# Linear attention's value product with the mixed x as the loaded operand; its norm and gate with tokens on partitions

## The chip, the cores and the metric

The kernel runs on all eight cores of one Trainium2 chip. Each core computes 64 of the 512 tokens and needs nothing of the others. The time is the device time of the slowest core, in microseconds (us). A core has TensorE (PE, matrix products; PEld is its loading of operands), VectorE (DVE), ScalarE (ACT), GpSimd (POOL), SyncE (SP, which only issues DMAs here), and 16 DMA engines.

## What is computed

One layer of an encoder, in f32. The part that the change touches is gated linear attention (GLA) with 4 heads, keys of width 64 and values of width 128:

```python
hn = rms_norm(h, norm_mix[i])
proj = hn @ w_in[i]
gq, gk, gv, glr, gog, aq, ak, av = jnp.split(proj, SPLIT_POINTS, axis=-1)
...
o = o_intra + o_inter
o = o * lax.rsqrt(jnp.mean(o * o, axis=-1, keepdims=True) + RMS_EPS) * head_norm.astype(f32)
o = o.transpose(0, 2, 3, 1, 4).reshape(b, s, GLA_V_W)
return (o * jax.nn.silu(out_gate.astype(f32))).astype(out_gate.dtype)
...
h = h + jnp.concatenate([o_gla, o_att], axis=-1) @ w_out[i]
h = h + peer_ffn(rms_norm(h, norm_ffn[i]), peer_wq[i], peer_subkeys[i], peer_u[i], peer_v[i])
```

Beside it stand band attention with 8 heads of width 64, the output projection, and peer_ffn: each token finds 8 x 16 experts among 16384 by the best scores against two sets of keys, gathers their rows of u and v, and adds them up, weighted. A gated embedding and a last norm end it.

## The kernel before

**Tiling.** Everything lies with 128 rows on partitions (P). A core sees up to 512 tokens (NT = 4 tiles of 128) and owns the last 64 (CHUNK). The width of 1024 is ND = 8 tiles. Weights come in 28 units of 128 x 8 x 256 (1 MB each, raw[n]), loaded in a fixed order by SP, each when its place in SBUF is free.

**Linear attention.** The scores of all 4 heads against the own 64 tokens (gla_scores_t, AT) aren't multiplied by values, since the values of all tokens are never formed. mix_x(d) (L613) multiplies tile d of the raw x by the scores: 4 products of 256 columns (4 heads x 64 tokens). ACT (even d) and DVE (odd d) copy the result to SBUF as AXG[:, d, head, token] (gla_mixed_x_t, L917 and L1177). mixed_values(d) (L624) then multiplies it by the value weights of each head; over the 8 values of d they add up in one bank, gla_o, with the 128 value columns of a head on partitions and 64 tokens in each of four blocks of columns. In f32 one such product is two records of matmul in the trace, and a transpose is one. The two alternate: mix_x(d), then mixed_values(d - 2); the last two come after the loop, the very last between the transposes of the attention probabilities (L642).

**Gate and norm.** The output gate comes out of halves("og0") and halves("og1") (L514): x of the own tokens is loaded, 64 columns wide, once for the upper and once for the lower half of the array, and 128 columns of weights stream through each half. ACT copies each to SBUF (L837), two transposes (L524) turn it to value columns on partitions, DVE multiplies by rstd of the tokens (L1170), ACT takes the Silu (L913). ACT squares gla_o (L923); a product with ones (L660) adds up the squares over the partitions; ACT takes the root (L938), DVE the reciprocal of 128 x 256 (L1188), multiplies gla_o by it (L1191) and then by head_norm and the gate (L1194) into MT, the input of the output projection.

**Order.** Each engine's program is one list, written out by hand, with waits on semaphores. On TensorE: og0, og1, mix_x(0), the two folds, the rounds of mix_x and mixed_values, transposes of probabilities, their product with the values (L654), L660, then the output projection (L514 again): first the attention half for all four units of weights (64 records), then the GLA half. Then come the queries of the experts, the key scores (L702), and products that fill the time until gathered rows are in. DVE picks the best experts, POOL issues one gather of 1 MB for each of 64 (L474; the last ones in parts), in a ring of 6 buffers. For each, DVE takes the product with x (L1308), ACT the Gelu (L977), DVE a diagonal (L1313), TensorE adds the row (L774).

**Banks.** A class, Banks, gives each result one of eight banks of PSUM in turn, from a list of names (early, late), and the waits for "full" and "read" by it. None in the list passes one bank over.

## Time and profile before

| | us |
|---|---|
| median of 3 runs (lowest to highest) | 360.65 (359.74 to 361.29) |
| the profiled execution | 360.63 |
| its slowest core, first to last instruction (span) | 358.9 |
| the other cores | 352.3 to 356.7 |
| TensorE busy | 298.3 (83% of the span) |
| VectorE busy | 207.0 (58%) |
| ScalarE busy | 88.1 (25%) |
| GpSimd busy | 101.0 (28%) |

The profile shows one execution on its slowest core; what lies between 358.9 and 360.63 is outside its first and last instruction. In the page's picture of the span a digit is the busy share of a fortieth of it, in tenths. Matmuls overlap, and a record's own length is longer than the distance to the next one, so the rate of a block is read from the start of one block to the start of the next. PEclk is the clock that TensorE was granted, 1.00 being 2.4 GHz and 0.5 being 1.2 GHz.

### The profile page before, as it was taken

What the parts mean: (1) busy time and instruction counts of PE and PEld (TensorE: products, weight loads), DVE (VectorE), ACT (ScalarE), POOL (GpSimd) and SP (SyncE); (2) the same over time, 40 slices, a digit from 0 to 9 for tenths busy, and PEclk for the clock granted to TensorE, in tenths of its full rate; (3) what the DMA queues carried; (4) which work ended last, traced back from release to release, by engine and by line L of the source; (5) the groups of instructions that cost most, each with busy time, mean ns of one, the idle gap of its engine ahead of it and who ended that gap; (6) DMA issues with size and microseconds to landing.
All of it is one profiled execution on the core that took longest, in us unless ns stands there. A gap on an engine that the chain in (4) does not pass through costs nothing.

```text
span 358.9 us, 4671 instructions; the slowest of 8 cores (352.3 to 358.9 us)
## 1 busy us (share of the span) xinstructions
PE 298.3 (83%) x1679; PEld 198.1 (55%) x1679; DVE 207.0 (58%) x633; ACT 88.1 (25%) x192; POOL 101.0 (28%) x114
## 2 busy tenths in 40 slices
PE   4999999999999999967678965779956966665794
PEld 3888889989999898522235721226612322222273
DVE  2761365896115276559875578855488855545515
ACT  2664328525103142110400102100104000000063
POOL 3860000810000023432343333442342432224004
PEclk9899999999999999998989999899998899999898
DMA  7999799964999939999999999999999999999400
GB/s 189 293 317 333 224 306 320 334 251 142 286 323 332 371 120 307 309 331 339 337 342 341 337 344 340 334 305 331 332 338 338 331 350 330 328 333 328 173 2 29
DMA packets 17254, 104.52 MB, mean 291 GB/s; under 512 B 2256, under 2 KB 3408, under 8 KB 5968
## 3 DMA queue, kind: packets, MB, share of 16 engines
q0 software_dynamic: 9504, 67.11, 55.6%
q1 hardware_dynamic: 7728, 37.12, 31.9%
q8 instruction: 13, 0.21, 0.3%
q14 instruction: 9, 0.07, 0.1%
HBM read 103.96 MB, written 0.26 MB: 290 GB/s over the span
## 4 chain that ended last, share of the span: by engine, by line
PE 47%; DMA 31%; DVE 16%; ACT 3%; issue 2%; DVEq 0%; POOLq 0%; ACTq 0%
DMA expert_row<-uv,expert 29%; PE bank L541 10%; PE bank L514 7%; PE bank L774 7%; DVE expert_row L1308 6%; PE bank L613 4%; DVE diag L1313 2%; PE bank L502 2%; PE bank L503 2%; PE bank L504 2%; PE bank L723 2%; PE bank L624 2%; DMA gains_x_t_first_weights<-first 2%; DVE hit L1286 2%; ACT gelu L977 1%
## 5 line engine op out<-in xcount | busy, mean ns | idle before, releaser
L774 PE MATMUL bank<-expert_row,diag 128*128 128x512 f32 x256 | 131.8, 648 | 50.3 <-DVE diag L1313 50.1
L774 PEld LDWEIGHTS bank<-expert_row,diag 128*128 128x128 f32 x256 | 47.0, 201 | 126.4 <-issue 125.8
L474 POOL DMA_INDIRECT expert_row<-uv,expert x62 | 68.0, 1096 | 129.2 <-PE bank L774 108.4
L1308 DVE SCALAR_TENSOR_TENSOR expert_row<-expert_row,xf 128x1024 f32<-128x1024 f32 x64 | 78.3, 1223 | 42.0 <-DMA expert_row<-uv,expert 41.7
L977 ACT ACTIVATE gelu<-acts 128x1 f32<-128x1 f32 x64 | 13.0, 203 | 166.4 <-DVE expert_row L1308 166.3
L1313 DVE TENSOR_SCALAR diag<-dup,gelu,gate 128x128 f32<-128x128 f32 x64 | 27.1, 424 | 26.8 <-ACT gelu L977 25.7
L723 PEld LDWEIGHTS bank<-h_gained_t,w_raw 128*128 128x128 f32 x192 | 22.9, 192 | 3.8 <-issue 3.8
L723 PE MATMUL bank<-h_gained_t,w_raw 128*128 128x64 f32 x192 | 22.6, 272 | 0.0
L502 PE MATMUL bank<-w_high,xg_t_high 128*128 128x256 f32 x64 | 18.4, 288 | 0.0
L503 PE MATMUL bank<-w_low,xg_t_high 128*128 128x256 f32 x64 | 18.1, 283 | 0.0
L504 PE MATMUL bank<-w_high,xg_t_low 128*128 128x256 f32 x64 | 18.1, 283 | 0.0
L452 POOL TENSOR_SCALAR bias<-valid,bias_far 128x320 f32<-128x320 f32 x4 | 5.4, 1354 | 40.7 <-DMA bias<-bias_near 40.7
L541 PE MATMUL bank<-xg_t_high,first_high 128*128 128x512 f32 x48 | 13.6, 422 | 3.4 <-DVE first_high L1032 3.4
L613 PE MATMUL bank<-gla_scores_t,x_rows 128*128 128x256 f32 x64 | 15.3, 385 | 0.0
L458 POOL COPY x_own_t<-x_own_t_in 128x512 f32<-128x512 f32 x1 | 0.6, 608 | 47.9 <-PE bank L514 47.9
L541 PEld LDWEIGHTS bank<-xg_t_high,first_high 128*128 128x128 f32 x48 | 9.7, 205 | 6.0 <-DVE first_high L1032 4.0
L1286 DVE SCALAR_TENSOR_TENSOR hit<-iota,pos_f,cand_experts 128x50 f32<-128x50 f32 x63 | 12.8, 268 | 0.3
L541 PE MATMUL bank<-xg_t_high,first_low 128*128 128x512 f32 x48 | 12.4, 395 | 0.0
L613 PEld LDWEIGHTS bank<-gla_scores_t,x_rows 128*128 128x128 f32 x64 | 11.6, 190 | 1.5 <-issue 0.2
L502 PEld LDWEIGHTS bank<-w_high,xg_t_high 128*128 128x128 f32 x64 | 12.3, 192 | 0.2 <-issue 0.2
L503 PEld LDWEIGHTS bank<-w_low,xg_t_high 128*128 128x128 f32 x64 | 12.3, 192 | 0.0
L504 PEld LDWEIGHTS bank<-w_high,xg_t_low 128*128 128x128 f32 x64 | 12.3, 191 | 0.0
(222 smaller groups left out, 402.2 us busy)
## 6 DMA issues: line engine op xcount, KB each, us to landing
w_raw<-weights SPq DMA_DIRECT2D x25, 1024.0 KB, 15.2
x_t_first_weights<-first SPq DMA_DIRECT2D x7, 640.0 KB, 12.9
x_rows<-x SPq DMA_DIRECT2D x4, 512.0 KB, 20.6
w_ple<-w_ple SPq DMA_DIRECT2D x2, 512.0 KB, 11.9
keys_t<-keys_t SPq DMA_DIRECT2D x1, 1024.0 KB, 20.4
expert_row<-uv,expert POOLq DMA_INDIRECT x62, 13.3
gains_x_t_first_weights<-first SPq DMA_DIRECT2D x1, 656.0 KB, 6.8
bias<-bias_near SPq DMA_DIRECT2D x1, 384.0 KB, 13.7
```

The source lines that it names most:

```text
L474: nc.gpsimd.indirect_dma_start(row[j % RING][:], None, ins["uv"], bass.IndirectOffsetOnAxis(ap=expert[:, j:j + 1], axis=0)).then_inc(s_row ...
L502: mm(o, XH[:, d, tok[t]], wh[s][:, d, :], start=(d == 0), stop=False)
L503: mm(o, XH[:, d, tok[t]], wl[s][:, d, :], start=False, stop=False)
L504: last = mm(o, XL[:, d, tok[t]], wh[s][:, d, :], start=False, stop=(d == ND - 1))
L514: last = mm(ps.at(name)[half * CHUNK:(half + 1) * CHUNK, 0:P], x[:, d, :], raw[n][:, d, half * P:(half + 1) * P], start=(d == first), stop ...
L541: last = mm(ps.at(name)[:], (FH if u_high else FL)[:, u, d, col], x[:, d, :], start=(d == 0 and made is s_hi0), stop=(d == ND - 1 and made ...
L613: last = mm(ps.at(("ax", d))[:, 0:UC], XR[t][:, d * P:(d + 1) * P], AT[:, :, t * CHUNK:(t + 1) * CHUNK], start=(t == 0), stop=(t == NT - 1))
L723: last = mm(ps.at(name)[:, side * CHUNK:(side + 1) * CHUNK], raw[n][:, d, side * DK:(side + 1) * DK], HT[:, d, :], start=(d == 0), stop=(d ...
L774: last = mm(acc[half][:], diag[j % DIAGS][:], row[j % RING][:, D + half * SEQ:D + (half + 1) * SEQ], start=False, stop=(j == PAIRS - 1))
L1286: ch.step(V_.scalar_tensor_tensor(out=hit[:, j % FOUND, :], in0=iota[:], scalar=posf[:, j:j + 1], in1=ce[:], op0=ALU.is_equal, op1=ALU.mul ...
L1308: V_.scalar_tensor_tensor(out=u, in0=u, scalar=1.0, in1=XF[:], op0=ALU.mult, op1=ALU.mult, accum_out=acts[:, j:j + 1]).then_inc(s_dot, 1)
L1313: V_.tensor_scalar(diag[j % DIAGS][:], dup[:], gel[:, j:j + 1], gate[:, j:j + 1], ALU.mult, ALU.mult)\
```

## The change

**Value product.** AXG[:, d, head] (64 columns) is now loaded and the 128 value weights of the head stream. Heads 0 and 2 go to the upper 64 partitions of gla_o, heads 1 and 3 to the lower 64, side by side in the array. gla_o now has tokens on partitions.

**Gate.** Silu is taken straight from the banks og0 and og1, scaled by rstd of the own tokens. That column (own_rstd) comes from one more product of one column beside the transpose of gq (dup_of[1] brings the last 64 tokens to both halves) and a copy on DVE. The copies og0 and og1 on ACT, the two transposes (og_t) and DVE's multiply go. A load of the table for Sqrt follows the Silu, where it stood behind the squares.

**Norm.** The squares are summed along the row by ACT itself, root and reciprocal are of 128 x 2, two products on DVE make gla_gated (GM), two transposes of TensorE turn it (gla_t, in the place of gla_ssq), and DVE scales it by head_norm into MT.

The core of the diff (a few indices of folds move by two, since og0 and og1 leave the list of parts):

```diff
--- before.py
+++ after.py
@@ -240,12 +240,13 @@
...
     QH = at("att_q_high", [P, HP, P], rm_at, F32R)
-    RM, w2 = own("gla_rms", [P, QK_W]), own("gate_w2", [P, QK_W])
+    GM, w2 = own("gla_gated", [P, QK_W]), own("gate_w2", [P, QK_W])
...
     gate_b, bias_far = own("gate_b", [P, NP]), own("bias_far", [P, HP])
-    head_norm = own("head_norm", [P, 1])
+    head_norm, own_rstd = own("head_norm", [P, 1]), own("own_rstd", [P, 1])
+    gla_sum, gla_rms, gla_inv = own("gla_sum", [P, NP]), own("gla_rms", [P, NP]), own("gla_inv", [P, NP])
     w_emb = [at("w_ple0", [P, D], b + 16 * KB), own("w_ple1", [P, D])]
@@ -262,16 +263,16 @@
...
     acc = bank[PSUM_RING:]
-    parts = ["gq", "aq0", "aq1", "og0", "og1"] + [f"wo{k}" for k in range(4)] + [("wq", 0, half) for half in range(2)] + \
+    parts = ["gq", "aq0", "aq1"] + [f"wo{k}" for k in range(4)] + [("wq", 0, half) for half in range(2)] + \
         [f"g{k}" for k in range(4)]
-    folds = ["gq_t", "aq0_t", "aq1_t", "og_t", "og_t"] + [f"wo{k}_t" for k in range(4)] + \
+    folds = ["gq_t", "aq0_t", "aq1_t"] + [f"wo{k}_t" for k in range(4)] + \
         [("q_t", 0, half) for half in range(2)] + [f"g{k}_t" for k in range(4)]
-    ps = Banks(nc, bank, parts)
+    ps = Banks(nc, bank, parts + ["og0", "og1", "gla_o"])
     early = ["gk0", "gk1", "ak0", "ak1", "ak2", "ak3", "rb", ("av", 0, 0), "glr", "gq", ("av", 0, 1), "z0", "z1", "aq0", "gq_t",
              ("av", 0, 2), "aq1", "aq0_t", "aq1_t", ("av", 0, 3), ("av", 1, 0), ("av", 1, 1), ("av", 1, 2), "gla_s0", "gla_s1"] + \
-        [("score", h) for h in range(HP)] + [("av", 1, 3), "gla_o", "og0", "og1", ("ax", 0), "og_t"] + \
+        [("score", h) for h in range(HP)] + [("av", 1, 3), "gla_o", "og0", "og1", ("ax", 0), None] + \
         [("ax", d) for d in range(1, 4)] + [None] + [("ax", d) for d in range(4, ND)] + [("p_t", h) for h in range(3)] + \
-        [None, ("p_t", 3), "pv0", "pv1", "gla_ssq"]
+        [None, ("p_t", 3), "pv0", "pv1", "gla_t"]
     ps.plan(early, len(bank))
@@ -300,7 +301,7 @@
...
     s_sq, s_mt, s_rb = sem("gla_squared"), sem("gla_out_steps"), sem("rstd_rows_made")
-    s_sg, s_hgt = sem("out_gate_scaled"), sem("h_gate_gained")
+    s_hgt = sem("h_gate_gained")
     s_best, s_gexp, s_gate, s_idx, s_sel = sem("best_found"), sem("gate_exp_made"), sem("gate_steps"), \
@@ -566,8 +567,10 @@
...
             halves("aq0", U_AQ[0], XG)
-            pe.wait_ge(s_const, 2)
-            fold_t("gq_t", 0).then_inc(*ps.made("gq_t"))
+            pe.wait_ge(s_const, 10)
+            pe.wait_ge(s_rstd, NT)
+            fold_t("gq_t", 0)
+            mm(ps.at("gq_t")[:, P:P + 1], dup_of[1][:], rstd[:, NT - 1:NT], start=True, stop=True).then_inc(*ps.made("gq_t"))
             rows(("av", 0, 2), U_AV, 2)
@@ -621,15 +624,14 @@
...
                 for h in range(GLA_HEADS):
-                    last = mm(ps.at("gla_o")[:, h * CHUNK:(h + 1) * CHUNK],
-                              raw[U_GV + h // 2][:, d, h % 2 * GLA_DV:(h % 2 + 1) * GLA_DV], AXG[:, d, h, :],
-                              start=(d == h == 0), stop=(d == ND - 1 and h == GLA_HEADS - 1))
-                if d == ND - 1:
-                    last.then_inc(*ps.made("gla_o"))
+                    m, half = divmod(h, 2)
+                    last = mm(ps.at("gla_o")[half * CHUNK:(half + 1) * CHUNK, m * GLA_DV:(m + 1) * GLA_DV], AXG[:, d, h, :],
+                              raw[U_GV + m][:, d, half * GLA_DV:(half + 1) * GLA_DV], start=(d == m == 0),
+                              stop=(d == ND - 1 and m == NP - 1))
+                    if d == ND - 1 and m == NP - 1:
+                        last.then_inc(*ps.made("gla_o"))
...
             mix_x(0)
-            fold_t("og_t", 3)
-            fold_t("og_t", 4, part=1, free=False).then_inc(*ps.made("og_t"))
             mix_x(1)
@@ -655,12 +657,14 @@
...
                     last.then_inc(*ps.made(f"pv{h // 2}"))
-            pe.wait_ge(s_sq, 1)
-            pe.wait_ge(*ps.is_free("gla_ssq"))
-            mm(ps.at("gla_ssq")[:, 0:UC], ones[:, 0:P], SQ[:], start=True, stop=True).then_inc(*ps.made("gla_ssq"))
+            pe.wait_ge(*ps.was_read("gla_o"))
+            pe.wait_ge(*ps.is_free("gla_t"))
+            for m in range(NP):
+                last = nc.tensor.transpose(ps.at("gla_t")[:, m * P:(m + 1) * P], GM[:, m * P:(m + 1) * P], ident[:])
+            last.then_inc(*ps.made("gla_t"))
...
             def add_t(k):
-                fold_t(f"wo{k}_t", 5 + k).then_inc(*ps.made(f"wo{k}_t"))
+                fold_t(f"wo{k}_t", 3 + k).then_inc(*ps.made(f"wo{k}_t"))
@@ -669,7 +673,7 @@
...
                     output(u, range(GLA_HEADS + 2 * k, GLA_HEADS + 2 * k + 2))
-            pe.wait_ge(s_mt, 2)
+            pe.wait_ge(*ps.was_read("gla_t"))
             for u in range(2):
@@ -907,10 +911,12 @@
...
                 A(S[:, h, :], S[:, h, :], ACT.Exp, bias=nmax[:, h:h + 1], accum_out=rsum[:, h:h + 1]).then_inc(s_p, 1)
-            halves("og0")
-            halves("og1")
-            act.wait_ge(*ps.was_read("og_t"))
-            A(SG[:], SG[:], ACT.Silu).then_inc(s_sg, 1)
+            act.wait_ge(*ps.was_read("gq_t"))
+            for m in range(NP):
+                act.wait_ge(*ps.is_full(f"og{m}"))
+                A(SG[:, m * P:(m + 1) * P], ps.at(f"og{m}")[:, 0:P], ACT.Silu, scale=own_rstd[:]).then_inc(*ps.read(f"og{m}"))
+            act.wait_ge(s_table, 1)
+            A(table_probe[:], eps[:], ACT.Sqrt).then_inc(s_table, 1)
@@ -920,9 +926,11 @@
...
             act.wait_ge(*ps.is_full("gla_o"))
-            A(SQ[:], ps.at("gla_o")[:, 0:UC], ACT.Square).then_inc(s_sq, 1)
-            act.wait_ge(s_table, 1)
-            A(table_probe[:], eps[:], ACT.Sqrt).then_inc(s_table, 1)
+            for m in range(NP):
+                A(SQ[:, m * P:(m + 1) * P], ps.at("gla_o")[:, m * P:(m + 1) * P], ACT.Square, accum_out=gla_sum[:, m:m + 1])\
+                    .then_inc(s_sq, 1)
+            act.wait_ge(s_sq, NP)
+            A(gla_rms[:], gla_sum[:], ACT.Sqrt, scale=1.0 / GLA_DV, bias=eps[:]).then_inc(s_sq, 1)
@@ -934,8 +942,6 @@
...
             attended(1)
-            act.wait_ge(*ps.is_full("gla_ssq"))
-            A(RM[:], ps.at("gla_ssq")[:, 0:UC], ACT.Sqrt, scale=1.0 / GLA_DV, bias=eps[:]).then_inc(*ps.read("gla_ssq"))
@@ -1085,7 +1091,8 @@
...
                                     scalar=GLA_DK ** -0.5, in1=RB[:, OWN:SEQ].unsqueeze(1).broadcast_to([P, NP, CHUNK]),
-                                    op0=ALU.mult, op1=ALU.mult).then_inc(*ps.read("gq_t"))
+                                    op0=ALU.mult, op1=ALU.mult)
+            V_.tensor_copy(own_rstd[:], ps.at("gq_t")[:, P:P + 1]).then_inc(*ps.read("gq_t"))
@@ -1166,12 +1173,6 @@
...
             value_rows(1, 3)
-            dve.wait_ge(*ps.is_full("og_t"))
-            V_.tensor_tensor(SG[:].rearrange("p (h t) -> p h t", h=GLA_HEADS),
-                             ps.at("og_t")[:, 0:UC].rearrange("p (h t) -> p h t", h=GLA_HEADS),
-                             RB[:, OWN:SEQ].unsqueeze(1).broadcast_to([P, GLA_HEADS, CHUNK]), ALU.mult)\
-                .then_inc(*ps.read("og_t"))
-
@@ -1183,16 +1184,20 @@
...
-
-            dve.wait_ge(*ps.was_read("gla_ssq"))
-            V_.reciprocal(RM[:], RM[:]).then_inc(s_mt, 1)
+            dve.wait_ge(s_sq, NP + 1)
+            V_.reciprocal(gla_inv[:], gla_rms[:]).then_inc(s_mt, 1)
             dve.wait_ge(s_mt, 1)
-            mixed = MT[:, 0:GLA_HEADS, :].rearrange("p h t -> p (h t)")
-            V_.tensor_tensor(mixed, ps.at("gla_o")[:, 0:UC], RM[:], ALU.mult).then_inc(*ps.read("gla_o"))
-            dve.wait_ge(*ps.was_read("gla_o"))
-            dve.wait_ge(s_sg, 1)
-            V_.scalar_tensor_tensor(out=mixed, in0=mixed, scalar=head_norm[:], in1=SG[:], op0=ALU.mult,
-                                    op1=ALU.mult).then_inc(s_mt, 1)
+            for m in range(NP):
+                dve.wait_ge(*ps.was_read(f"og{m}"))
+            for m in range(NP):
+                last = V_.scalar_tensor_tensor(out=GM[:, m * P:(m + 1) * P], in0=ps.at("gla_o")[:, m * P:(m + 1) * P],
+                                               scalar=gla_inv[:, m:m + 1], in1=SG[:, m * P:(m + 1) * P], op0=ALU.mult,
+                                               op1=ALU.mult)
+            last.then_inc(*ps.read("gla_o"))
+
+            dve.wait_ge(*ps.is_full("gla_t"))
+            V_.tensor_scalar(MT[:, 0:GLA_HEADS, :].rearrange("p h t -> p (h t)"), ps.at("gla_t")[:, 0:UC], head_norm[:], None,
+                             ALU.mult).then_inc(*ps.read("gla_t"))
...
```

TensorE, one round of mixed x and value product (before; L613 and L624 are mix_x and mixed_values):

```order
L613 MATMUL bank<-gla_scores_t,x_rows_99 128x256
L624 MATMUL bank<-gla_mixed_x_t,w_raw_113 128x64 [waits bank_free6,bank_free1,raw_loaded_9,raw_loaded_6]
L624 MATMUL bank<-gla_mixed_x_t,w_raw_113 128x64
L624 MATMUL bank<-gla_mixed_x_t,w_raw_118 128x64 x2
L613 MATMUL bank<-gla_scores_t,x_rows_96 128x256 [waits bank_free5]
```

The same place now (L616 and L628):

```order
L616 MATMUL bank<-gla_scores_t,x_rows_99 128x256
L628 MATMUL bank<-w_raw_113,gla_mixed_x_t 64x128 [waits bank_free6,bank_free1,raw_loaded_9,raw_loaded_6]
L628 MATMUL bank<-w_raw_113,gla_mixed_x_t 64x128
L628 MATMUL bank<-w_raw_118,gla_mixed_x_t 64x128 x2
L616 MATMUL bank<-gla_scores_t,x_rows_96 128x256 [waits bank_free5]
```

Number, order and waits stay; the shape goes from 128x64 to 64x128.

ACT from the exponentials of attention to the first mixed x, before:

```order
L909 ACTIVATE att_scores,att_rsum<-att_scores,att_nmax 128x512 [waits att_max] x4
L837 ACTIVATE product_160<-bank 128x128 [waits bank_full1,bank_full7]
L837 ACTIVATE product_159<-bank 128x128 [waits bank_full2,bank_full0]
L913 ACT_TABLE_LOAD
L913 ACTIVATE silu_gate<-silu_gate 128x256 [waits bank_free2]
L917 ACTIVATE gla_mixed_x_t<-bank,gains_t 128x256 [waits bank_full1]
```

And now:

```order
L913 ACTIVATE att_scores,att_rsum<-att_scores,att_nmax 128x512 [waits att_max] x4
L917 ACT_TABLE_LOAD [waits bank_full7]
L917 ACTIVATE silu_gate<-bank,own_rstd 128x128 [waits bank_free6]
L917 ACTIVATE silu_gate<-bank,own_rstd 128x128 [waits bank_full0]
L919 ACT_TABLE_LOAD
L919 ACTIVATE table_probe<-eps 128x1 [waits tables_in]
L923 ACTIVATE gla_mixed_x_t<-bank,gains_t 128x256 [waits bank_full1]
```

bank_full7 is og0. Both table loads now stand ahead of the first mixed x.

## Rows read from the trace of the kernel before

**Rows 1.** The page, the span in 40 slices: busy tenths of TensorE.
```profile
PE   4999999999999999967678965779956966665794
```

**Rows 2.** Table by stage: PE, PEld, DVE, ACT, POOL busy, PEclk, DMA share, GB/s.
```profile
88.00:127.00 39.00, 38.86 (x375) 35.15 (x374) 9.51 (x20) 8.10 (x22) 0.61 (x1) 1.00 1.00 330
129.00:133.00 4.00, 4.00 (x40) 3.83 (x38) 3.86 (x36) 1.62 (x3) 1.22 (x1) 1.00 0.00 0
260.00:320.00 60.00, 40.97 (x86) 14.31 (x84) 40.11 (x137) 6.91 (x23) 20.96 (x20) 0.94 0.99 335
162.00:172.00 10.00, 6.58 (x11) 1.93 (x9) 8.80 (x53) 0.73 (x4) 3.52 (x3) 0.83 0.99 336
```

**Rows 3.** The chain of waits, 100 to 150 us: start us, us, what.
```profile
113.85 5.44 PE bank L514 x96
...
126.95 0.62 PE bank L702 x4
...
148.12 10.76 DMA expert_row<-uv,expert
```

**Rows 4.** Timeline of TensorE's matmuls, 83 to 114 us: start us, us, ..., xrecords.
```profile
83.10 3.71 PE L514 MATMUL bank<-w_raw,own_gained 128*64 128x128 f32 x64
86.75 1.99 PE L613 MATMUL bank<-gla_scores_t,x_rows 128*128 128x256 f32 x8
88.58 0.38 PE L524 MATMUL bank<-ident,product 128*128 128x128 f32 x2
88.80 3.62 PE L613 MATMUL bank<-gla_scores_t,x_rows 128*128 128x256 f32 x16
92.25 1.00 PE L624 MATMUL bank<-gla_mixed_x_t,w_raw 128*128 128x64 f32 x8
93.09 1.95 PE L613 MATMUL bank<-gla_scores_t,x_rows 128*128 128x256 f32 x8
94.87 1.00 PE L624 MATMUL bank<-gla_mixed_x_t,w_raw 128*128 128x64 f32 x8
...
105.35 1.89 PE L624 MATMUL bank<-gla_mixed_x_t,w_raw 128*128 128x64 f32 x16
107.08 0.61 PE L642 MATMUL bank<-ident,att_scores 128*128 128x128 f32 x4
...
113.26 0.60 PE L660 MATMUL bank<-gla_squares,ones 128*128 128x256 f32 x2
113.78 5.51 PE L514 MATMUL bank<-w_raw,mixed_t 128*64 128x128 f32 x96
```

**Rows 5.** The same timeline, half-array blocks between transposes.
```profile
119.49 1.09 PE L514 MATMUL bank<-w_raw,mixed_t 128*64 128x128 f32 x16
120.51 0.33 PE L524 MATMUL bank<-ident,product 128*128 128x128 f32 x1
120.77 0.66 PE L514 MATMUL bank<-w_raw,mixed_t 128*64 128x128 f32 x8
121.36 0.33 PE L524 MATMUL bank<-ident,product 128*128 128x128 f32 x1
```

**Rows 6.** Timelines of ACT and of DVE.
```profile
84.35 0.19 ACT L909 ACTIVATION_READ_ACCUMULATOR att_scores<-att_scores,att_nmax 128x1 f32 x1
...
108.57 0.38 ACT L923 ACTIVATE gla_squares<-bank 128x256 f32<-128x256 f32 x1 [5.16 <-PE bank L624]
108.97 1.28 ACT L925 ACT_TABLE_LOAD   x1
...
68.47 1.03 DVE L1119 TENSOR_TENSOR gla_q_blocks<-gla_q,own_sums 64x256 f32<-64x256 f32 x2 [1.43 <-ACT own_sums L895]
...
109.01 1.89 DVE L1185 COPY att_p_t<-bank 128x512 f32<-128x512 f32 x3 [0.59 <-PE bank L642]
...
116.79 0.48 DVE L1194 SCALAR_TENSOR_TENSOR mixed_t<-mixed_t,head_norm,silu_gate 128x256 f32<-128x256 f32 x1
```

**Rows 7.** Timeline of POOL: the first gather.
```profile
130.71 1.22 POOL L474 DMA_INDIRECT expert_row<-uv,expert  x1 [9.34 <-DVE expert L1246]
```

More of the change, by code:

```diff
@@ L694, in query_t @@
                     name = ("q_t", 0, half)
-                    fold_t(name, 9 + half).then_inc(*ps.made(name))
+                    fold_t(name, 7 + half).then_inc(*ps.made(name))
             def key_scores(r):
@@ L802, in fold_gate @@
             def fold_gate(k):
-                fold_t(f"g{k}_t", 11 + k).then_inc(*ps.made(f"g{k}_t"))
+                fold_t(f"g{k}_t", 9 + k).then_inc(*ps.made(f"g{k}_t"))
             pe.wait_ge(s_hgt, 1)
```

## The prediction

> **What bounds the kernel now.** The page first: TensorE is busy in nearly every slice of the first four tenths of the span and has gaps only later [rows 1]. The table by stage says what each part waits for [rows 2]. From 88 to 127 us TensorE is busy all the time at its full clock (column PEclk 1.00, 2.4 GHz), while DVE and ACT are mostly idle. DMA is at 1.00 there as well, but it loads weights in advance: from 129 to 133 us it moves nothing, so it has caught up before anything needs it. In the stage of the experts (260 to 320 us stands for it), TensorE has gaps and the DMA share is 0.99 at 335 GB/s. That is the gathering of 64 rows of the expert table, and nothing on the compute engines shortens it. The chain of waits ties the two together [rows 3]: it runs through TensorE without a break (32 + 64 records of the output projection, then the key scores at 126.95) and only at 148.12 does it go over to a gather. The first gather is issued at 130.71 [rows 7], 3.8 us after the key scores began. So the kernel is a stretch bound by TensorE, then a transfer of fixed length that starts when that stretch lets it. What TensorE saves before 127 us moves the first gather, and with it the end, by the same amount. What ACT or DVE save there is worth nothing unless TensorE waits for them.
>
> **The value product.** Old rhythm in the stretch where mixed x and value product alternate [rows 4]: from 92.25 (8 records of L624) over 93.09 (8 records of L613) to the next L624 at 94.87, 2.62 us a round, 0.84 of it L624. A record there streams 64 columns but loads 128, and goes at 0.84 / 8 = 0.105 us. The new form loads 64 columns, streams 128 and puts two heads in the two halves of the array. The kernel has such work already, L514 (tiles 128*64): 64 records from 83.10 to 86.75, 3.65 us, 0.057 each [rows 4]. At that price 64 records would take 3.65 instead of 6.77 (six blocks of 0.84 and one of 1.73).
>
> But L514 has that price in a long run, and the new blocks are 8 records long between full-array work. What changing between the two costs can be read too [rows 5]. Eight half-array records between two transposes take 120.77 to 121.36 = 0.59, sixteen 119.49 to 120.51 = 1.02: 0.43 for each eight, and 0.16 once for the way in and out. The two records of L660 before a half-array block take 113.26 to 113.78 = 0.52 [rows 4]; at the full-array rate of this width (16 in 88.80 to 92.25, 0.216 each) they would take 0.43, so entering costs another 0.09. And the first mixed x after a half-array block took 86.75 to 88.58 = 1.83 where an undisturbed one takes 93.09 to 94.87 = 1.78. New round: 0.09 + 0.59 + 1.83 = **2.51**, a saving of 0.11, not of 0.38.
>
> The Trainium skill, page "TensorEngine Tiling (Array Packing)", section Key Properties, has the rule that speaks against the change: going from one tiling mode to another drains the engine, while going from tile to tile within a mode does not. The switches just read agree with it. By this rule a round is worth 0.11; without it, 0.4.
>
> The sum over the stage: five single rounds save 5 x 0.11 = 0.55. The double block of 16 took 105.35 to 107.08 = 1.73; new it takes 1.02, plus 0.09 to enter and 0.06 on the first transpose behind it (a lone one between half-array blocks takes 120.51 to 120.77 = 0.26, of which 0.11 is its own and 0.09 the next entry): 1.17, saving 0.56. The last eight, between transposes, took 0.84, new 0.09 + 0.59 + 0.06 = 0.74: 0.10. Together **1.21**.
>
> **What goes and comes around it on TensorE.** The two folds of the output gate are gone: 88.58 to 88.80 = **0.22** saved. The sum of squares by ones (L660, 0.52 with its entry) gives way to two transposes at 0.11 each (four of L642 take 107.08 to 107.53) plus the 0.09 entry, 0.31: **0.21** saved. Added is a product with one streamed column beside the fold of gq: two records that still load 128 columns, for which I take the pitch of L624, 0.108 in the block of 16: **0.22** lost. Its cost is between nothing (in the shadow of its neighbours) and 0.25.
>
> **What ACT and DVE get.** The gate: its Silu goes up before the mixed x, and each of Silu and Sqrt loads its table there. The first load waits for og0, which is in after half of the L514 block, at about 84.9; 1.28 us [rows 6] later it is 86.2, og1 is in at 86.75, the two products are bounded by 0.38 (the squares of the same tile), a second load by 1.28 and the probe by 0.2: 88.6. The first mixed x is ready at 88.58 and its copy needed at 92.25, so 3 us cover this; each us beyond would be paid. The loads leave the place after the squares, where nothing waited for them. The multiply of the gate by rstd leaves DVE and a copy of one column comes at about 58 us, 0.2 by the smallest ACT operation [rows 6]; DVE has 1.43 us to spare at 68.47, where it waits for ACT [rows 6], before anything of it is due on TensorE.
>
> The norm: before, its last product ended at 117.27 while TensorE had 64 records of the attention half to do from 113.78 on, until 117.4: no wait, so shortening this part (256-column reciprocal and all) gains nothing. Now the gated tile must be ready earlier, before its transposes, due at 113.26 in old times. Value product complete 108.37, squares from 108.57, two with a read-out each, at most 2 x (0.38 + 0.19), square root 0.2: 109.9. DVE is copying probabilities until 110.90 [rows 6], then reciprocal 0.2 and two products, at most 0.48 each (L1194 does the whole 256 columns in that): 112.1. Slack 1.2 us, and both sides move up together. The scaling behind the transposes (0.48) has the 64 records, 3.66 us, as cover. No DMA is added; those that wait for og0, og1, the last mixed x and the value product go out up to 1.4 us sooner into a queue that is full anyway.
>
> **Sum.** 1.21 + 0.22 + 0.21 - 0.22 = 1.42 us. The profiled execution took 360.63 (span 358.9), as good as the median 360.65. 360.63 - 1.42 = **359.2 us**, 0.4% less. All eight cores run the same instructions, so the slowest moves with the rest. About 0.5%, 1.8 us, is what a measurement of this kernel tells from no change; the forecast lies inside.
>
> **Rivals.**
> A. The two halves overlap freely and the switches come for nothing. The value product saves 6.77 - 3.65 = 3.12, the squares 0.30, the folds 0.22, less 0.22: 3.4, **357.2 us**. For it: 0.057 a record in L514. Against it: the switches [rows 5]. The page's section Theoretical Speedup has up to 2x where a dimension is 64 or less; by it the time would be that of this case. Chance 0.15.
> B. The change doesn't do what it says: a short block of 8 with four different loads costs as much as the old one, 0.84 with its switches, and the double block too. Left are the folds and the squares against the added product: 0.2, **360.4 us**. The same time comes out if the first gather doesn't move because the weights in front of it aren't in, but the DMA is at 0.00 from 129 to 133 us. Chance 0.14.
> C. Slower: the clock. The many short drains are pauses, and the granted clock falls where TensorE pauses. The stretch 162 to 172 us has PEclk 0.83 after waits of TensorE for diag: 3.4 of 10 us at 1.2 GHz [rows 2]. In the stretch bound by TensorE one such fall costs 1.7 us, so it decides from one on (360.9), and two give 360.63 - 1.42 + 3.4 = **362.6 us**. Against it: the blocks between transposes [rows 5] alternate in the same way at PEclk 1.00. Chance 0.09; a gated tile that comes more than 1.2 us late belongs to this side too, but needs 4.4 us to reach it.
>
> **Chances.** Forecast 0.62, A 0.15, B 0.14, C 0.09. Of the forecast, with the price of a switch uncertain by some 0.07 us in eight places, about three tenths lie beyond 1.8 us of gain. Faster by over 0.5%: 0.62 x 0.3 + 0.15 = 0.34; slower: 0.09; within: 0.57. The range goes from a little below A to a little above one fall of the clock and no gain: **356.9 to 361.0**.
>
> **What would show it.** A round of mixed x and value product of 2.51 us (2.62 before; about 2.2 if A holds, 2.6 if B), the last record of the value product 1.2 us after the folds' 0.22 ahead of its old distance from the first mixed x, no wait of TensorE for DVE ahead of the two transposes, PEclk 1.00 up to the gathers, and the first gather about 1.4 us sooner with the time from it to the end unchanged. It would be wrong if a round is shorter than 2.4 us, or if the first gather moves and the end does not.

## The result, and the profile after

The changed kernel takes **358.05 us** (median of 30 runs, 356.68 to 360.75), the kernel before 359.83 beside it. The ratio is 0.9952, 95% interval 0.9937 to 0.9967: a gain of 1.7 us (1.2 to 2.3), 0.48%. That lies on the border of what a measurement tells from no change; the interval does not reach 1. The profiled execution took 357.55 us, its span was 355.8. (Some executions run some per cent longer, with a lower granted clock on one of the two groups of four cores; medians of the experiments include them, ratios leave them out, and column_moved has a single undisturbed time, 358.04 us, and no ratio.)

The page after, the span in 40 slices (granted clock, TensorE, DMA), and the busy times:

```profile
PE 295.3 (83%) x1679; PEld 193.5 (54%) x1679; DVE 204.4 (57%) x634; ACT 88.0 (25%) x194; POOL 100.1 (28%) x114
...
PE   5999999999999999964868975969965775666794
...
PEclk9999999999999999999899999699989899999999
DMA  7999699984999959999999999999999999999500
```

The shape is that of [rows 1]: TensorE full in the first four tenths, with gaps behind them. The table by stage after, columns as in [rows 2]:

```profile
86.00:125.00 39.00, 38.86 (x386) 32.26 (x387) 7.58 (x20) 7.92 (x24) 0.61 (x1) 1.00 0.99 320
...
128.00:131.00 3.00, 3.00 (x30) 3.00 (x29) 2.89 (x30) 2.27 (x4) 1.77 (x2) 1.00 0.01 3
260.00:320.00 60.00, 39.01 (x76) 14.03 (x75) 38.39 (x129) 6.91 (x23) 21.06 (x18) 0.94 0.99 335
```

The granted clock stays at 1.00 (2.4 GHz) up to the gathers, so none of the switches between full-array and half-array work has cost any clock. The DMA is idle from 128 to 131 us as it was before, and the expert stage is limited by the same 335 GB/s. PEld busy in the stretch falls from 35.15 to 32.26 us, since the value product loads 64 columns instead of 128.

TensorE's timeline after (start us, us, line, tiles, shapes, records), which answers to [rows 4]:

```profile
85.79 5.45 PE L616 MATMUL bank<-gla_scores_t,x_rows 128*128 128x256 f32 x24
91.17 0.66 PE L628 MATMUL bank<-w_raw,gla_mixed_x_t 128*64 128x128 f32 x8
91.76 1.99 PE L616 MATMUL bank<-gla_scores_t,x_rows 128*128 128x256 f32 x8
93.68 0.66 PE L628 MATMUL bank<-w_raw,gla_mixed_x_t 128*64 128x128 f32 x8
...
103.73 1.09 PE L628 MATMUL bank<-w_raw,gla_mixed_x_t 128*64 128x128 f32 x16
104.75 0.66 PE L644 MATMUL bank<-ident,att_scores 128*128 128x128 f32 x4
105.34 0.66 PE L628 MATMUL bank<-w_raw,gla_mixed_x_t 128*64 128x128 f32 x8
...
107.30 3.74 PE L656 MATMUL bank<-att_p_t,att_values 128*128 128x128 f32 x32
110.87 0.38 PE L663 MATMUL bank<-ident,gla_gated 128*128 128x128 f32 x2
111.19 5.46 PE L515 MATMUL bank<-w_raw,mixed_t 128*64 128x128 f32 x96
```

A round is 91.17 to 93.68 = 2.51 us; it was 2.62. The eight records take 0.59 (91.17 to 91.76), the mixed x behind them 1.92. The last line, the output projection, is one run of 96 records, as in [rows 4].

All eight cores have the same distances between marks on TensorE, to 0.02 us and with the exceptions named below. Each mark is the start of a record: the last one of the first stage (L541 before, L542 after, which the change leaves alone), the fold of gq, the first mixed x, the last record of the attention product, the first of the output projection, the first of the key scores. The kernels of the experiments stand beside the two:

| | before | after | value_alone | rest_alone | pairs | one_block | twice | same_half | column_moved | joined |
|---|---|---|---|---|---|---|---|---|---|---|
| gq's fold to the first mixed x | 29.06 | 29.28 | 29.06 | 29.28 | 29.29 | 29.28 | 29.27 | 29.28 | 29.05 | 25.33 |
| to the last record of the attention product | 26.40 | 24.97 | 25.18 | 26.18 | 23.92 | 22.92 | 28.46 | 25.05 | 24.97 | 26.31 |
| to the output projection | 0.64 | 0.42 | 0.64 | 0.42 | 0.42 | 0.42 | 0.42 | 0.42 | 0.42 | 0.42 |
| to the key scores | 13.16 | 13.11 | 13.16 | 13.11 | 13.11 | 13.11 | 13.11 | 13.11 | 13.11 | 13.11 |
| end of the first stage to the key scores | 84.31 | 82.84 | 83.16 | 84.05 | 81.80 | 80.80 | 86.33 | 82.92 | 82.66 | 80.22 |

(In the fourth row value_alone has 13.29 on three of its eight cores, and column_moved 13.51 on one; the cause is open. The expectations below count some stretches to the record behind the attention product, which is 0.11 us more: 26.51 before and 25.08 after, for 26.40 and 24.97 here.) In the last row the two kernels differ by 84.31 - 82.84 = 1.47 us. From the key scores to the first gather it is 3.76 us in both, to the first matmul on expert rows 18.97 in both, and from that one to the last 194.28 before and 193.98 after (mean of the cores). So the time went where it was looked for: the saving of TensorE moves the gathers, and the gathers keep their length. By the span's own time the first gather is 2.65 us sooner (130.71 to 128.06), more than 1.47: the first stage ended 1.2 us sooner in this execution, which is no part of the change. Key scores and first gather after, on TensorE and on POOL:

```profile
124.29 0.65 PE L706 MATMUL bank<-keys_t,peer_q_t 128*64 128x128 f32 x5
```

```profile
128.06 1.22 POOL L475 DMA_INDIRECT expert_row<-uv,expert  x1 [9.34 <-DVE expert L1251]
```

ACT after (the last column names how long it was idle and who released it), which answers to the first half of [rows 6]:

```profile
84.23 1.28 ACT L917 ACT_TABLE_LOAD   x1 [0.65 <-PE bank L515]
85.53 0.78 ACT L917 ACTIVATE silu_gate<-bank,own_rstd 128x128 f32<-128x128 f32 x2
86.32 1.28 ACT L919 ACT_TABLE_LOAD   x1
...
87.83 0.47 ACT L923 ACTIVATE gla_mixed_x_t<-bank,gains_t 128x256 f32<-128x256 f32 x1
```

Both table loads are over before the copy of the first mixed x at 87.83, which is needed at 91.17. ACT's squares (the first line and the last of four) and DVE after, the norm and the gate:

```profile
106.07 0.28 ACT L930 ACTIVATE gla_squares<-bank 128x128 f32<-128x128 f32 x1 [4.27 <-PE bank L628]
106.50 0.20 ACT L930 ACTIVATION_READ_ACCUMULATOR gla_squares<-bank 128x1 f32 x1
...
108.43 0.15 DVE L1188 RECIPROCAL gla_inv<-gla_rms 128x2 f32<-128x2 f32 x1
108.62 0.61 DVE L1193 SCALAR_TENSOR_TENSOR gla_gated<-bank,gla_inv,silu_gate 128x128 f32<-128x128 f32 x2
111.29 0.48 DVE L1199 TENSOR_SCALAR mixed_t<-bank,head_norm 128x256 f32<-128x256 f32 x1 [2.06 <-PE bank L663]
```

The gated tile is ready at 109.23, and TensorE wants it at 110.87.

### The profile page after: what moved, and what is told of

It reads as the page before. It is cut to its first block, busy times and chain, and to the rows that moved or that the text cites. A ratio compares the mean times of both kernels' runs of the same rounds, so it can differ in the third digit from the quotient of the medians.

```text
span 355.8 us, 4673 instructions; the slowest of 8 cores (350.5 to 355.8 us)
## 1 busy us (share of the span) xinstructions
PE 295.3 (83%) x1679; PEld 193.5 (54%) x1679; DVE 204.4 (57%) x634; ACT 88.0 (25%) x194; POOL 100.1 (28%) x114
## 4 chain that ended last, share of the span: by engine, by line
PE 48%; DMA 29%; DVE 15%; ACT 3%; issue 3%; POOL 1%; DVEq 0%; POOLq 0%; ACTq 0%
DMA expert_row<-uv,expert 25%; PE bank L542 10%; PE bank L778 8%; PE bank L515 7%; DVE expert_row L1313 6%; PE bank L616 4%; DMA expert_row<-uv,last_expert_parts 3%; PE bank L503 2%; DVE diag L1318 2%; PE bank L504 2%; PE bank L505 2%; PE bank L727 2%; DVE hit L1291 2%; DMA gains_x_t_first_weights<-first 2%; PE bank L628 1%
## 5 line engine op out<-in xcount | busy, mean ns | idle before, releaser
L778 PE MATMUL bank<-expert_row,diag 128*128 128x512 f32 x256 | 130.3, 640 | 51.3 <-DVE diag L1318 50.6
L475 POOL DMA_INDIRECT expert_row<-uv,expert x62 | 69.1, 1115 | 129.2 <-PE bank L778 108.1
L453 POOL TENSOR_SCALAR bias<-valid,bias_far 128x320 f32<-128x320 f32 x4 | 4.6, 1139 | 40.7 <-DMA bias<-bias_near 40.7
L542 PE MATMUL bank<-xg_t_high,first_high 128*128 128x512 f32 x48 | 13.6, 422 | 2.3 <-DVE first_high L1038 2.3
L616 PE MATMUL bank<-gla_scores_t,x_rows 128*128 128x256 f32 x64 | 15.4, 389 | 0.0
L616 PEld LDWEIGHTS bank<-gla_scores_t,x_rows 128*128 128x128 f32 x64 | 11.7, 190 | 2.4 <-issue 1.0
L542 PEld LDWEIGHTS bank<-xg_t_high,first_high 128*128 128x128 f32 x48 | 9.7, 205 | 5.1 <-DVE first_high L1038 3.0
L542 PE MATMUL bank<-xg_t_high,first_low 128*128 128x512 f32 x48 | 12.3, 391 | 0.0
```

Of the source, the lines that this page charges most:

```text
L475: nc.gpsimd.indirect_dma_start(row[j % RING][:], None, ins["uv"], bass.IndirectOffsetOnAxis(ap=expert[:, j:j + 1], axis=0)).then_inc(s_row ...
L542: last = mm(ps.at(name)[:], (FH if u_high else FL)[:, u, d, col], x[:, d, :], start=(d == 0 and made is s_hi0), stop=(d == ND - 1 and made ...
L616: last = mm(ps.at(("ax", d))[:, 0:UC], XR[t][:, d * P:(d + 1) * P], AT[:, :, t * CHUNK:(t + 1) * CHUNK], start=(t == 0), stop=(t == NT - 1))
L778: last = mm(acc[half][:], diag[j % DIAGS][:], row[j % RING][:, D + half * SEQ:D + (half + 1) * SEQ], start=False, stop=(j == PAIRS - 1))
```

## The experiments

Twelve runs in three batches of four, each batch beside the kernel before on its own chip. That one took 359.46, 359.01 and 357.24 us there, so times are compared by ratio. The theory is that of the prediction: the gain is what the short half-array blocks save on TensorE, each reduced by the price of its way in and out, plus the small steps around them, and it reaches the end one for one.

**value_alone**: only the value product is new.

```diff
-                    last = mm(ps.at("gla_o")[:, h * CHUNK:(h + 1) * CHUNK],
-                              raw[U_GV + h // 2][:, d, h % 2 * GLA_DV:(h % 2 + 1) * GLA_DV], AXG[:, d, h, :],
...
+                    last = mm(ps.at("gla_o")[half * CHUNK:(half + 1) * CHUNK, m * GLA_DV:(m + 1) * GLA_DV], AXG[:, d, h, :],
+                              raw[U_GV + m][:, d, half * GLA_DV:(half + 1) * GLA_DV], start=(d == m == 0),
```

> The kernel before with one part of the change: the value product loads the mixed x and puts two heads side by side; gate, norm and everything else as before (so the norm sums over the wrong rows here, at the same cost). Theory 1 (half-array records are cheap, each way in and out of half-array work costs): from the first mixed x to the product with ones 26.51 us become 25.30, the round of mixed x and value product is 2.51 us instead of 2.62, the time falls by 1.2 us, 0.3%. Rival (the two halves overlap freely, most of the gain is this part's): a round of 2.2 us, the stretch 23.4, the time falls by 3.1 us.

358.97 us, ratio 0.9971 (0.9954 to 0.9988), 1.0 us faster. On TensorE 26.40 became 25.18, that is 1.22. The round, from its timeline:

```profile
93.46 0.66 PE L625 MATMUL bank<-w_raw,gla_mixed_x_t 128*64 128x128 f32 x8
94.05 1.99 PE L613 MATMUL bank<-gla_scores_t,x_rows 128*128 128x256 f32 x8
95.97 0.66 PE L625 MATMUL bank<-w_raw,gla_mixed_x_t 128*64 128x128 f32 x8
```

2.51 us again. The value product alone carries 1.2 of the 1.47 us.

**rest_alone**: all of the change but the value product.

```diff
-                    last = mm(ps.at("gla_o")[half * CHUNK:(half + 1) * CHUNK, m * GLA_DV:(m + 1) * GLA_DV], AXG[:, d, h, :],
...
+                    last = mm(ps.at("gla_o")[:, h * CHUNK:(h + 1) * CHUNK],
+                              raw[U_GV + h // 2][:, d, h % 2 * GLA_DV:(h % 2 + 1) * GLA_DV], AXG[:, d, h, :],
```

> The changed kernel with the value product as before the change (value columns on partitions, so that norm and gate work on the wrong layout, at the same cost); gate, norm and the column of rstd are as changed. Theory 1: against the kernel before two folds (0.22) and half of the product with ones (0.21) go, and the 0.06 us that the output projection waited for the old norm; the column adds 0.22 between gq's fold and the first mixed x. From there 26.51 us become 26.29, from the end of the attention product to the key scores 13.69 become 13.42; net 0.27 us, 0.1%. Rival (the gain is in the norm and gate, whose work on DVE and ACT shrank): at least 1 us of the 1.7 measured.

359.37 us, ratio 0.9986 (0.9967 to 1.0005). The time can't tell this from nothing, the trace can: 84.05 against 84.31, a gain of 0.26. Gate, norm and transposes add up to a quarter of a microsecond, since all they touch on ACT and DVE is covered.

**pairs** and **one_block**: the same products in fewer half-array blocks. The changed kernel has seven blocks: five single ones between mixed x, a double one, and one between transposes. Pairs makes four double ones; one_block puts all 64 records in one place, behind the last mixed x and the first four transposes of probabilities.

```diff
-            for d in range(2, ND):
+            for d in range(2, ND, 2):
                 mix_x(d)
+                mix_x(d + 1)
                 mixed_values(d - 2)
-            mixed_values(ND - 2)
+                mixed_values(d - 1)
...
                 if h == 0:
+                    mixed_values(ND - 2)
                     mixed_values(ND - 1)
```

```diff
-            mix_x(0)
-            mix_x(1)
-            for d in range(2, ND):
+            for d in range(ND):
                 mix_x(d)
-                mixed_values(d - 2)
-            mixed_values(ND - 2)
...
-                    mixed_values(ND - 1)
+                    for d in range(ND):
+                        mixed_values(d)
```

> The changed kernel with the same records, but two tiles of mixed x and then two value products at a time: 4 half-array blocks of 16 records instead of 6 of 8 and one of 16. Theory 1 (0.30 us for each block: 0.09 to enter, 0.16 inside and out, 0.05 on the mixed x behind): 3 blocks fewer save 0.90 us, from the first mixed x to the transposes of the gated tile 25.08 become 24.2. Rival (a short block is slow because of its own operands, four different loads for eight records): nothing changes, 25.1.

> The changed kernel with all eight tiles of mixed x first and all value products in one block of 64 records behind the first transposes of probabilities. Theory 1: 6 blocks fewer save 6 x 0.30 = 1.8 us, 25.08 become 23.3, and the time falls by 1.8 against the changed kernel, to about 1.0% under the kernel before. Rival (own operands are slow): 25.1, no gain. Second rival (the gain is lost again since the value product ends nearer to where its norm is needed and later weights are loaded later): 23.3 in the stretch but a wait ahead of the transposes of the gated tile, or key scores not earlier.

pairs: 357.03 us, ratio 0.9927 (0.9900 to 0.9954). one_block: 355.33 us, ratio 0.9883 (0.9848 to 0.9917). The timeline of pairs:

```profile
94.31 1.09 PE L628 MATMUL bank<-w_raw,gla_mixed_x_t 128*64 128x128 f32 x16
95.34 3.72 PE L616 MATMUL bank<-gla_scores_t,x_rows 128*128 128x256 f32 x16
98.99 1.09 PE L628 MATMUL bank<-w_raw,gla_mixed_x_t 128*64 128x128 f32 x16
```

and of one_block:

```profile
86.89 14.08 PE L616 MATMUL bank<-gla_scores_t,x_rows 128*128 128x256 f32 x64
100.81 0.60 PE L640 MATMUL bank<-ident,att_scores 128*128 128x128 f32 x4
101.34 3.71 PE L628 MATMUL bank<-w_raw,gla_mixed_x_t 128*64 128x128 f32 x64
104.99 1.53 PE L640 MATMUL bank<-ident,att_scores 128*128 128x128 f32 x12
```

Two rounds of pairs take 4.68 us (94.31 to 98.99), against 5.02 (twice 2.51). In one_block the 64 records take 101.34 to 104.99 = 3.65 us, the price of a long run. The stretch of 24.97 us fell by 1.05 with three blocks fewer and by 2.05 with six fewer: 0.35 and **0.34 us for every block that goes**, at the same work. That is the price of a way in and out, found without reading it off single records. The rival that a short block is slow because of its own four different loads falls, as the same records with the same loads became faster in longer blocks. So does the one that one_block pays for its later value product at the norm, since the 0.42 and the 13.11 of the table stay. It explains why the change got 1.2 us out of a product whose records alone could give 6.77 - 3.65 = 3.1.

The Trainium skill, page "TensorEngine Tiling (Array Packing)", section Key Properties, says that changing the tiling mode drains the engine. The two runs agree in that each change of mode costs time, and they put a number on it here: 0.34 to 0.35 us for each pair of changes.

**twice**: the value product of every d made twice, the second time in the same block.

```diff
-                for h in range(GLA_HEADS):
+                for n, h in enumerate(list(range(GLA_HEADS)) * 2):
...
```

> The changed kernel with every value product done twice, both added up (the norm cancels the factor of two): 64 more half-array records, in the same blocks. It asks whether a us on TensorE in this stretch is a us at the end. Theory 1 (TensorE binds up to the first gather, and the gathers behind it last as long as before): 64 x 0.0545 = 3.5 us more from the first mixed x to the end of the attention product (24.97 to 28.5), first gather 3.5 later, and the time up by 3.5 to about 361.5. Rival (the gathers or the loads of weights hide part of it): the stretch grows by 3.5, the time by less than 2.

361.29 us, ratio 1.0077 (1.0056 to 1.0098). The stretch went from 24.97 to 28.46, +3.49 us for 64 records, 0.0545 each: inside a block they cost about what L514 costs in its long run, 0.057 [rows 4]. Its round is 2.95 us:

```profile
92.52 1.09 PE L628 MATMUL bank<-w_raw,gla_mixed_x_t 128*64 128x128 f32 x16
93.55 1.99 PE L616 MATMUL bank<-gla_scores_t,x_rows 128*128 128x256 f32 x8
95.47 0.77 PE L628 MATMUL bank<-w_raw,gla_mixed_x_t 128*64 128x128 f32 x10
```

In time the difference to the changed kernel is 3.2 us by medians and 4.5 (about 0.9 either way) by ratios, from two different chips; the trace has 3.49. Beside same_half below, which ran on the same chip and is 0.08 us from the changed kernel on TensorE, it is 3.1 us by ratios (about 1.2 either way), where the traces have 3.41. So time on TensorE in this stretch is time at the end; the rival, under 2 us, falls.

**same_half**: the heads in the order 0, 2, 1, 3, so that records in a row go to the same half of the array.

```diff
-                for h in range(GLA_HEADS):
+                for h in (0, 2, 1, 3):
```

> The changed kernel with the heads in the order 0, 2, 1, 3: two products in a row to the upper half of the array, then two to the lower, where the changed kernel takes turns. Theory 1 (the halves work side by side only as far as neighbouring instructions go to different halves): each block of 8 records grows, by 0.11 us at the pitch of 0.069 that the products of x and identity (four in a row to one half) have in the trace of the kernel before, 0.9 in all, or by up to 0.3, 2.5 in all, if nothing overlaps; the time up by as much. Rival (the engine finds the overlap by itself, whatever the order): 24.97 from the first mixed x to the end of the attention product, no change.

358.17 us, ratio 0.9992 (0.9968 to 1.0017). The stretch is 25.05 us, only 0.08 longer than in the changed kernel:

```profile
91.91 0.66 PE L628 MATMUL bank<-w_raw,gla_mixed_x_t 128*64 128x128 f32 x8
92.50 1.99 PE L616 MATMUL bank<-gla_scores_t,x_rows 128*128 128x256 f32 x8
94.42 0.67 PE L628 MATMUL bank<-w_raw,gla_mixed_x_t 128*64 128x128 f32 x8
```

The rival held: a block of eight takes 0.59 us in this order too (91.91 to 92.50), so the program needn't take turns between the halves for them to overlap. The ratio is 0.4% above that of the changed kernel, with the same median (358.17 and 358.05) and a faster kernel before beside it. The 0.08 us doesn't explain that. By TensorE's last row this kernel should be 1.4 us under the kernel before, and its time can't be told from it; so the time of the change itself rests on its own 30 runs and on value_alone's.

**column_moved**: the one-column product from gq's fold to a place where TensorE waited.

```diff
-            pe.wait_ge(s_rstd, NT)
-            fold_t("gq_t", 0)
-            mm(ps.at("gq_t")[:, P:P + 1], dup_of[1][:], rstd[:, NT - 1:NT], start=True, stop=True).then_inc(*ps.made("gq_t"))
+            fold_t("gq_t", 0).then_inc(*ps.made("gq_t"))
...
+            pe.wait_ge(s_rstd, NT)
+            pe.wait_ge(*ps.is_free("aq1_t"))
+            mm(ps.at("aq1_t")[:, P:P + 1], dup_of[1][:], rstd[:, NT - 1:NT], start=True, stop=True)
```

> The changed kernel with the one-column product of rstd moved from behind gq's fold to ahead of aq1's fold, where TensorE waits 0.3 us for ACT's copy. Theory 1 (its 0.22 us can lie in that wait): from gq's fold to the first mixed x 29.28 us become 29.06, as before the change. Rival (the wait and the product add up, since both need the full array): 29.28 again.

The trace decides here. The first row of the table goes back from 29.28 to 29.05: the 0.22 us are gone. In the changed kernel the product stands between a fold and gq's neighbours:

```profile
56.52 0.33 PE L525 MATMUL bank<-ident,product 128*128 128x128 f32 x1
56.68 0.28 PE L573 MATMUL bank<-rstd,dup_of 128*128 128x1 f32 x2
```

and moved it lies between the two folds of aq, where TensorE waits for the second product anyway:

```profile
60.72 0.33 PE L525 MATMUL bank<-ident,product 128*128 128x128 f32 x1
60.88 0.28 PE L577 MATMUL bank<-rstd,dup_of 128*128 128x1 f32 x2
61.19 0.33 PE L525 MATMUL bank<-ident,product 128*128 128x128 f32 x1
```

**joined**: one_block and column_moved together, and the output gate's products (half-array too) put in front of the value product, so that 128 half-array records form one block. (ACT's Silu and its two table loads go behind the copies of the mixed x with them.)

```diff
             for h in range(HP):
...
                 if h == 0:
-                    mixed_values(ND - 1)
+                    halves("og0", U_OG, XG)
+                    halves("og1", U_OG + 1, XG)
+                    for d in range(ND):
+                        mixed_values(d)
```

> The best version that the earlier runs point to: one block of value products, the column of rstd moved, and the two products of the output gate (64 half-array records) taken from ahead of the mixed x to the front of that block, so that there is one way in and out less. Theory 1 (0.35 us for each block that is gone, as measured with 3 and 6 blocks fewer): from gq's fold to the end of the attention product 54.25 us in the changed kernel and 52.20 with one block become 52.20 - 0.22 - 0.35 = 51.6; the time 2.6 us under the changed kernel and 4.3 under the kernel before, ratio 0.988. Rival (the gate now comes too late: its Silu and both table loads stand between the last mixed x and the squares on ACT, and two units of weights are loaded 15 us later): the gated tile is awaited, or a unit of weights, and the gain is at most that of one block, 2.05.

355.37 us, ratio 0.9903 (0.9887 to 0.9918), 3.5 us faster than before. Its block:

```profile
95.96 0.60 PE L638 MATMUL bank<-ident,att_scores 128*128 128x128 f32 x4
96.49 3.71 PE L515 MATMUL bank<-w_raw,own_gained 128*64 128x128 f32 x64
100.03 3.66 PE L626 MATMUL bank<-w_raw,gla_mixed_x_t 128*64 128x128 f32 x64
103.63 1.53 PE L638 MATMUL bank<-ident,att_scores 128*128 128x128 f32 x12
```

From gq's fold to the end of the attention product it takes 25.33 + 26.31 = 51.64 us (54.25 in the changed kernel, 52.20 in one_block): the 0.22 of the column and 0.34 of one more block are gone. The later gate isn't waited for, the third row of the table is 0.42 as in the others. To the key scores it is 4.1 us shorter than before, in time 3.5. In that profile the expert stage took 195.11 us (mean of the cores, 193.98 after). Also the last weights landed 0.8 to 4.1 us after the first gather was issued, on the five cores whose trace has the landing; before, they had landed 1.1 to 3.5 us ahead of it. So a rival stood up: with the gathers this early, the last weights are still in the DMA queues before them and take part of the gain back.

**one_block_again, joined_again, joined_less, before_less**: the last batch tests that rival on one chip. The two "less" kernels don't load weights 25, 26 and 27, so nothing but gathers is in the queues by then. Their last gate reads one unit of weights four times in place of four, which gives a wrong output at the same work.

```diff
             unit(24)
-            sp.wait_ge(*ps.is_full("gla_o"))
-            unit(25)
-            unit(26)
-            sp.wait_ge(*ps.is_full("wo0"))
-            unit(LAST)
...
-            halves("g1", U_GATE + 1, HT)
+            halves("g1", U_GATE, HT)
```

> The version with one block of value products once more, on the same chip as the joined one, to tell which is the faster. By TensorE's stretch alone it is 0.56 us behind the joined one (key scores 80.80 us after the first stage against 80.22 before). If the queue of DMAs is now what sets the first gathers (last weights land 0.2 to 5.2 us after the first gather is issued, where in the kernel before they land 1.1 to 3.5 us ahead of it), both have the same time, 1.0% under the kernel before.

> The joined version once more, on the same chip as the one before it. By TensorE's stretch alone 4.1 us under the kernel before, 0.9886. If the DMA queue takes part of it back, as the stretch from the first to the last expert on TensorE suggests (195.1 us on average of the cores, where it was 194.3 before), 3.0 to 3.5 us under it, 0.990 to 0.992.

> The joined version without the last three loads of weights, 3 MB (all four products of the last gate read the same unit, so its output is not the layer's). Theory 1 (in the joined version the weights are still coming in when the gathers start, and the gathers pay for it): the last weights land before the first gather is issued, the stretch from the first to the last expert goes back to about 194.0, and the time falls by 1 to 3 us against the joined version. Rival (the longer stretch of experts was chance, the gathers have their own fixed length): no change beyond 0.3%.

> The kernel before without the same three loads of weights. Theory 1 (there the queue is empty for 3 to 4 us ahead of the first gather, so loads in front of it cost nothing): no change, within 0.3% of the kernel before. Rival (weights and gathers share the memory all along, any 3 MB less is worth 9 us of DMA somewhere): faster by 1 us or more.

| | ratio (95%) | expert stage, us | last weights' landing less first gather, us (cores whose trace has it) |
|---|---|---|---|
| one_block_again | 0.9909 (0.9881 to 0.9937) | 191.35 | |
| joined_again | 0.9883 (0.9854 to 0.9912) | 192.39 | 0.5 to 3.1 |
| joined_less | 0.9892 (0.9863 to 0.9921) | 192.04 | -9.3 to -5.7 |
| before_less | 0.9996 (0.9972 to 1.0020) | 191.62 | -13.6 to -10.1 |

One core of joined_again and the same of joined_less, columns as in [rows 2]:

```profile
128.00:132.00 4.00, 4.00 (x36) 3.84 (x35) 3.72 (x22) 2.33 (x6) 1.52 (x2) 1.00 0.86 295
```

```profile
120.00:128.00 8.00, 7.86 (x104) 7.12 (x101) 3.89 (x31) 1.71 (x5) 0.97 (x1) 1.00 0.01 3
128.00:132.00 4.00, 4.00 (x39) 4.00 (x38) 3.75 (x29) 3.33 (x5) 2.12 (x3) 1.00 0.47 133
```

The queues are empty in joined_less from 120 to 128 us (DMA share 0.01), and in joined_again they are at 0.86 when the gathers start. The time is the same to 0.1%, and so is that of before_less against before. The rival falls: late weights don't hold up the end here. Nor did the 195.11 us of joined come back on this chip. What took 0.6 us of joined's gain on the first one isn't settled. But all three kernels with a ratio in that batch came out slower against the kernel before than TensorE's last row says: same_half by 1.1 us, twice by 0.7, joined by 0.6. They share the same runs of the kernel before, and a sample of these that came out low would do it; that isn't shown.

one_block and joined (0.9883 and 0.9909, 0.9903 and 0.9883 in two batches) are both about 1% under the kernel before, and beat the changed kernel as well. Between the two TensorE differs by 0.58 us, which the times can't show.

## Why the prediction came out as it did

The forecast was 359.2 us and the time 358.05. A part of that is the level of the runs, since the kernel before went from 360.65 to 359.83. As a difference it said 1.42, TensorE saved 1.47, and the time fell by 1.7 (1.2 to 2.3). "Within 0.5%" got the most chance, and 0.48% is just there.

- **What bounds the kernel.** Held. 1.47 us saved ahead of the key scores, 3.76 us from there to the first gather unchanged, the gathers as long as before.
- **The round, 2.51.** Held to the hundredth in after and in value_alone. The double block and the last eight were priced in the same way; with the folds' 0.22 the stretch should lose 1.43, and it went from 26.40 to 24.97.
- **Squares for two transposes, 0.21.** Held: 0.64 became 0.42.
- **The added column, 0.22.** Held: 29.06 became 29.28, and column_moved took it away again.
- **ACT's table loads, covered.** Held. The first copy of mixed x starts at 87.83, 3.3 us before it is needed.
- **The norm: "no wait, so shortening this part gains nothing".** This step missed, by 0.05 us. Before, the last DVE product ended at 116.79 + 0.48 = 117.27 [rows 6]. The 96 records of the output projection took 113.78 to 119.23 = 5.45, and now 111.19 to 116.58 = 5.39. The prediction compared 117.27 with the 117.4 at which the 64 records should end, and took a margin of 0.1 us for certain that lies inside the estimate's own error. From the output projection to the key scores it is 13.16 before and with the old norm (value_alone), 13.11 in each kernel with the new one.
- **The gated tile's slack, 1.2.** The side was right and the size off: it is 1.6 us (109.23 to 110.87). The two DVE products were put at 0.48 each by the one over 256 columns and took 0.61 together; the squares with their read-outs took 106.07 to 106.70, 0.63 where at most 1.14 was allowed.
- **The way in and out.** This price was too small. Read from rows 5 as 0.16 between transposes and 0.14 in a round; summed over a block that goes away the runs have 0.34 to 0.35. The forecast of the change wasn't hurt, since it used the length of whole rounds. The expectation of one_block was: it took 0.30 a block and got 1.8 us where 2.05 were to be had. The 0.04 missing are the full-array work behind a block: the prediction took 1.78 us for eight undisturbed records of mixed x, from rows in which the old product stands on both sides. One_block has 64 of them in a run, 86.89 to 100.81 = 13.92, so eight undisturbed ones take 1.74, against 1.92 behind a half-array block.
- **Rival A** (free overlap, 357.2) is ruled out by the round of 2.51; its 0.057 a record holds inside blocks only (twice, one_block). **Rival B** (nothing gained) is ruled out by value_alone, whose interval leaves out 1. **Rival C** (the clock) didn't occur: 1.00 through the stretch.

## What to carry to other kernels

Price half-array work by the block and not by the record: here 0.055 us a record, and 0.34 us once per block for going in and coming out. Above the 1.74 us of its mixed x, a block of eight cost 2.51 - 1.74 = 0.77 where the old form cost 0.88, and the whole product gained 1.2 us (value_alone); in one block it gained 3.3 (22.92 against the 26.18 of rest_alone). So before such a product is put between full-array work, look for an order of the program in which it stands in one piece, next to other half-array work. Small products with one streamed column cost two loads (0.22 us) in a full TensorE and nothing in one of its waits.

## What was not expected

- The order of the heads hardly matters: with two heads in a row on one half instead of alternating ones, the stretch is 0.08 us longer (25.05 against 24.97).
- Weights that land up to 3 us after the first gather was issued cost nothing that could be measured (joined_again against joined_less, 0.9883 and 0.9892).
- The stage of the experts differed by 2 us between the last batch and all other runs, 191.4 to 192.4 against 193.8 to 195.1, more than all that the change brings. Kernels are told apart only beside the kernel before on the same chip.
